# Row factors spread by DMA through DRAM instead of by TensorE, with rows squared earlier, in a hybrid encoder layer

**Trace summary.** How to read it: one execution, slowest core, us unless ns; L and a number is a source line. 1 busy time by engine, 2 the same in 40 slices (tenths; PEclk the granted TensorE clock), 3 DMA queues, 4 the chain that set the end, 5 groups by cost and what they waited for, 6 DMA issues and landing times.

```text
span 882.5 us, 13277 instructions; the slowest of 8 cores (877.5 to 882.5 us)
## 1 busy us (share of the span) xinstructions
PE 830.1 (94%) x4336; PEld 419.0 (47%) x4336; DVE 574.8 (65%) x857; ACT 378.6 (43%) x761; POOL 258.7 (29%) x515
## 2 busy tenths in 40 slices
PE   4989898789999999989999999989999999999993
PEld 1445554354444554554444554554444554554441
DVE  1566464569886636659887556568886554558884
ACT  3344237442336446452336456443335545432331
POOL 0014203113443333212444224222344323312343
PEclk9899899899999999999999999999999999999997
DMA  8857447427784641608695533608496434004584
GB/s 262 268 191 254 164 134 201 136 58 229 239 296 134 191 139 53 191 9 279 195 270 204 172 100 111 187 6 286 155 290 224 144 94 145 1 1 143 171 266 184
DMA packets 44130, 149.51 MB, mean 169 GB/s; under 512 B 5440, under 2 KB 5728, under 8 KB 43936
## 3 DMA queue, kind: packets, MB, share of 16 engines
q1 hardware_dynamic: 34912, 115.37, 43.7%
q0 software_dynamic: 9152, 33.30, 9.5%
HBM read 115.06 MB, written 33.55 MB: 168 GB/s over the span
## 4 chain that ended last, share of the span: by engine, by line
PE 78%; issue 6%; DVE 5%; DMA 4%; POOL 3%; ACT 1%; SPq 1%; DVEq 0%; ACTq 0%; POOLq 0%
PE p_M L513 31%; PE p_M L674 25%; PE p_M L512 10%; PE p_M L593 5%; DMA s_T<-w_out 2%; PE p_M L657 2%; DMA s_E<-identf 1%; PE p_M L610 1%; DVE s_T L929 1%; PE p_M L568 1%; DVE s_T L928 1%; PE p_M L636 1%; PE p_M L545 1%; POOL s_stt L973 1%; POOL s_stt L984 1%
## 5 line engine op out<-in xcount | busy, mean ns | idle before, releaser
L513 PE MATMUL p_M<-s_H,s_wi 128*128 128x512 bf16 x1536 | 353.7, 385 | 1.4 <-DVE s_H L854 1.4
L513 PEld LDWEIGHTS p_M<-s_H,s_wi 128*128 128x128 bf16 x1536 | 150.5, 99 | 184.9 <-issue 10.0
L989 POOL TENSOR_TENSOR s_gu<-s_gu,s_sga 128x512 bf16<-128x512 bf16 x64 | 75.2, 1175 | 245.0 <-ACT s_sga L749 245.0
L782 ACT ACTIVATE s_gv<-p_M 128x512 f32<-128x512 f32 x128 | 75.3, 593 | 156.1 <-PE p_M L674 156.1
L674 PE MATMUL p_M<-s_wo,s_sgb 128*128 128x512 bf16 x512 | 120.9, 379 | 0.0
L674 PE MATMUL p_M<-s_wo,s_gu 128*128 128x512 bf16 x512 | 120.9, 379 | 0.0
L512 PE MATMUL p_M<-s_wi,s_H 128*128 128x512 bf16 x512 | 115.1, 383 | 6.0 <-ACT s_sga L749 4.9
L946 DVE TENSOR_TENSOR s_zt<-p_M,s_postg 128x512 f32<-128x512 f32 x128 | 82.4, 686 | 38.8 <-ACT s_gv L782 37.2
L854 DVE TENSOR_TENSOR s_H<-s_xt,p_M 128x1024 bf16<-128x1024 f32 x64 | 73.9, 1219 | 48.8 <-PE p_M L568 43.4
L884 DVE SCALAR_TENSOR_TENSOR p_M<-p_M,s_cols,s_cst 128x512 f32<-128x512 f32 x64 | 48.1, 751 | 70.8 <-PE p_M L610 70.7
L512 PEld LDWEIGHTS p_M<-s_wi,s_H 128*128 128x128 bf16 x512 | 49.8, 98 | 65.5 <-issue 8.8
(11 more groups left out here) (99 smaller groups left out, 874.3 us busy)
## 6 DMA issues: line engine op xcount, KB each, us to landing
s_xt<-xT SPq DMA_DIRECT2D x64, 512.0 KB, 7.0
s_xs<-x SPq DMA_DIRECT2D x56, 512.0 KB, 7.9
s_he<-x SPq DMA_DIRECT2D x24, 512.0 KB, 6.2
s_ho<-x SPq DMA_DIRECT2D x24, 512.0 KB, 5.8
out<-s_he POOLq DMA_DIRECT2D x24, 512.0 KB, 3.6
out<-s_ho POOLq DMA_DIRECT2D x23, 512.0 KB, 5.2
s_vn<-x SPq DMA_DIRECT2D x16, 512.0 KB, 6.1
out<-s_vn POOLq DMA_DIRECT2D x16, 512.0 KB, 5.2
```

The costliest lines, as they stand in the source:

```text
L513: return h.matmul(pm[:].rearrange("p (a c) -> p a c", a=2), lhsT=wi[:, k, c0 + 128 * j:c0 + 128 * (j + 1)], rhs=halves(Hn[:, k, :]), start ...
L782: h.activation(out=gv[j % 2][:], in_=pM[bank[kind, o, dh]][:], func=AF.Square, scale=1.0 / 32.0, accum_out=col(SSY, 2, o, dh))._wait_ge(mm ...
L989: h.tensor_tensor(out=gus, in0=gus, in1=sga[o % 2][:], op=ALU.mult)._wait_ge(sga_done, o + 1).then_inc(gm_done, 1)
```

**Starting point.**

| | before |
|---|---|
| time, median of 3 | 885.45 us (883.07 to 897.77) |
| time of the profiled execution | 884.04 us |
| its span, slowest core | 882.5 us |
| spans of all cores | 877.5 to 882.5 us |
| mean granted clock of the cores | 0.979 to 0.987 |
| TensorE matmul busy | 830.1 us, 94% |
| VectorE busy | 574.8 us, 65% |
| ScalarE busy | 378.6 us, 43% |
| GpSimd busy | 258.7 us, 29% |
| TensorE's share of the chain that ended last | 78% |

**Reference program.**

```python
def reference(x, pre_g, post_g, w_in, ln_g, ln_b, w_s, b_s, w_f, b_f, w_out):   # x (32, 2048, 1024) f32
    h = rms_norm(x, pre_g)                    # x * rsqrt(mean(x*x) + eps) * g
    p = einsum('bsd,de->bse', h, w_in)        # 1024 -> 2560
    u_a, v_a, g_a, z_b, g_b = split(p, ...)   # 512 each
    a = spatial_gating(gelu(u_a), gelu(v_a), w_s, b_s, ln_g, ln_b) * silu(g_a)
        # u * (W_s layer_norm(v) + b_s), in chunks of 128 rows, 4 heads
    b = fourier_mix(z_b, w_f, b_f) * silu(g_b)
        # Re(FFT over 2048 rows and 128 channels of a group) @ w_f + b_f
    y = einsum('bse,ed->bsd', concatenate([a, b], -1), w_out)
    return x + rms_norm(y, post_g)
```

**Modification.**

- The squares of block m's rows move ahead: the first two of the four come at place 8 of block m - 2's tasks, the other two at the start of block m - 1. Their loads move with them.
- GpSimd's add and power (rp) stand at place 2 of the tasks, and are followed by a DMA of the 512 factors to a small DRAM tensor; at place 4 (rq) a second DMA reads them back, broadcast to all 128 partitions, into an SBUF buffer that the Fourier tiles also use. VectorE's multiplication (h) waits for this DMA and reads SBUF instead of PSUM. TensorE's rb, and the split in two parts, are gone from block 2 on.
- In the last block of a batch h comes at place 6 instead of 8.
- The layer norm takes both statistics of a pair of tiles and then both normalisings.
- The Fourier tiles are spaced by one gb projection each, and three ga projections instead of two stand after the last tile and before B.
- The output projection makes its two halves one after the other, each with a signal of its own. At the very end the last three stores are issued by SyncE and ScalarE instead of GpSimd and SyncE.

```diff
@@ -110,12 +110,15 @@
 
     mixed = four("ga", 0) + four("gb", 1) + four("ga", 1)
     after = {i + 1: [("WZ", i)] for i in range(8)}
-    for i, t in ((2, ("x", 8)), (3, ("x", 9)), (5, ("x", 10)), (6, ("x", 11)), (8, ("rb", 2))):
+    for i, t in ((2, ("x", 8)), (3, ("x", 9)), (5, ("x", 10)), (6, ("x", 11))):
         after[i] = after[i] + [t]
+    after[7] = after[7] + [("rp", 2), ("rq", 2)]
     for i in range(4):
         after.setdefault(8 + i, []).append(("h", 8 + i))
     yield from run(mixed, after)
     yield from z(0) + z(1)
+    yield from some("x", 12, 13)
+    yield from some("xl", 14, 15)
     yield ("const", 0)
     yield from four("gate", 0) + four("gate", 1)
     for b in range(NB):
@@ -128,12 +131,15 @@
             m = n + 1
             at = {4: [("fold", n)]}
             if m < N:
-                at[0] = [("x", 4 * m), ("x", 4 * m + 1), ("xl", 4 * m + 2), ("xl", 4 * m + 3)]
-                at[5] = [("x", 4 * m + 2), ("x", 4 * m + 3)]
-            loads = [("xt", m + 1), ("xl", 4 * m + 4), ("xl", 4 * m + 5)] if m + 1 < N else []
+                at[0] = [("x", 4 * m + 2), ("x", 4 * m + 3)]
+                at[2] = [("rp", m)]
+                at[4] = at.get(4, []) + [("rq", m)]
+            if m + 1 < N:
+                at[0] += some("xl", 4 * m + 4, 4 * m + 5)
+                at[8] = some("x", 4 * m + 4, 4 * m + 5) + some("xl", 4 * m + 6, 4 * m + 7)
+            loads = [("xt", m + 1)] if m + 1 < N else []
             if blk < 3:
                 tasks = v + u + gb + z(n) + ga
-                at[10] = [("rb", m)]
                 for i in range(4):
                     at[11 + i] = [("h", 4 * m + i)]
                 at[15] = loads
@@ -146,19 +152,20 @@
                 t = [tile(b, i) for i in range(5)]
 
                 yield ("fold", n)
-                del at[4]
+                at[4] = [t for t in at.get(4, []) if t[0] != "fold"]
                 tasks = v + u[0:3] + z(n) + [("zN", b)] + u[3:4]
-                tasks += t[0] + gb[0:1] + t[1] + gb[1:3] + t[2] + gb[3:4] + t[3] + ga[0:1] + t[4] + ga[1:3] + [("B", 16 * b + g) for g in range(4)] + ga[3:4] + gate
+                tasks += t[0] + gb[0:1] + t[1] + gb[1:2] + t[2] + gb[2:3] + t[3] + gb[3:4] + t[4] + ga[0:3] + [("B", 16 * b + g) for g in range(4)] + ga[3:4] + gate
                 if m < N:
-                    at[3] = at.pop(5)
-                    at[8] = [("rb", m)] + four("h", m)
-                    at[15] = loads
+                    at[6] = four("h", m)
+                    at[9] = loads
                 at[18] = [("xr", 16 * b + p) for p in range(5)]
             yield from run(tasks, at)
         yield ("xr", 16 * b + 5)
         for p in range(16):
+            if p == 15 and b == NB - 1:
+                yield ("wb", 16 * b + 14)
             yield ("wf", 16 * b + p)
-            if p >= 1:
+            if p >= 1 and (p < 15 or b < NB - 1):
                 yield ("wb", 16 * b + p - 1)
                 if p + 5 < 16:
                     yield ("xr", 16 * b + p + 5)
...
@@ -490,8 +495,10 @@
                         d._wait_ge(mm["gate"], 16 * b + 12 + 4 * (s - 4))
                     d.then_inc(ld_xr[s], 16)
             o = 16 * NB - 1
+            i = out_chunk(14)
+            h.dma_start(out=out_h[NB - 1, i * 128:(i + 1) * 128, :], in_=xr[14 % N_XR])._wait_ge(fin_done, o).then_inc(st_last[2], 16)
             i = out_chunk(15)
-            h.dma_start(out=out_h[NB - 1, i * 128:(i + 1) * 128, 0:512], in_=xr[15 % N_XR][:, 0:512])._wait_ge(fin_done, o + 1).then_inc(st_last, 16)
+            h.dma_start(out=out_h[NB - 1, i * 128:(i + 1) * 128, 0:512], in_=xr[15 % N_XR][:, 0:512])._wait_ge(fin_done, o + 1).then_inc(st_last[0], 16)
 
         @block.tensor
         def _(h):
@@ -550,23 +557,11 @@
                 elif kind == "rb":
 
                     bank_free(kind, o)
-                    if o < 2:
-                        for i in range(4):
-                            m = h.matmul(pM[bank[kind, o, 0]][:, 128 * i:128 * (i + 1)], lhsT=col(RX, 1, 4 * o + i).broadcast_to([128, 128]), rhs=identf,
-                                         start=True, stop=True)
-                            if i == 0:
-                                m._wait_ge(r_done, o + 1)
-                        m.then_inc(mm["rb"], 1)
-                        continue
-                    if o == 2:
-                        h.wait_ge(ld_id, 16)
-                    h.wait_ge(rh_done, rb_count(o))
-                    h.wait_ge(rl_done, rb_count(o))
                     for i in range(4):
-                        for part in range(2):
-                            c = 8 * part + 4 * (o % 2) + i
-                            m = h.matmul(pM[bank[kind, o, 0]][:, 128 * i:128 * (i + 1)], lhsT=rhl[:, c:c + 1].broadcast_to([128, 128]), rhs=ident[:],
-                                         start=part == 0, stop=part == 1)
+                        m = h.matmul(pM[bank[kind, o, 0]][:, 128 * i:128 * (i + 1)], lhsT=col(RX, 1, 4 * o + i).broadcast_to([128, 128]), rhs=identf,
+                                     start=True, stop=True)
+                        if i == 0:
+                            m._wait_ge(r_done, o + 1)
                     m.then_inc(mm["rb"], 1)
                 elif kind == "WZ":
                     if o == 0:
@@ -668,13 +663,13 @@
                     bank_free(kind, o, 1)
                     c = out_chunk(i)
                     ts = slice(c * 128, (c + 1) * 128)
-                    for e in range(8):
-                        lhsT = gu[:, e, ts] if e < 4 else sgb[:, e - 4, ts]
-                        for dh in range(2):
+                    for dh in range(2):
+                        for e in range(8):
+                            lhsT = gu[:, e, ts] if e < 4 else sgb[:, e - 4, ts]
                             m = h.matmul(pM[bank[kind, o, dh]][:], lhsT=lhsT, rhs=wo[:, e, dh * 512:(dh + 1) * 512], start=e == 0, stop=e == 7)
                             if e == 0 and dh == 0 and i % 4 == 0:
                                 m._wait_ge(bo_done, 16 * b + i + 4)
-                    m.then_inc(mm["wf"], 1)
+                        m.then_inc(mm["wf"], 1)
                 elif kind == "const":
                     h.wait_ge(ld_wsT, 16)
                     for var in range(2):
...
@@ -776,20 +771,30 @@
                         if j >= 2:
                             h.wait_ge(sqy_done, j - 1)
                         if o >= 8 and dh == 0:
-                            h.wait_ge(sy_done, o - 7)
+                            h.wait_ge(ty_done, o - 7)
                         if o % 16 == 0 and dh == 0:
                             h.wait_ge(vn_done, 16 * (o // 16) + 16)
                         h.activation(out=gv[j % 2][:], in_=pM[bank[kind, o, dh]][:], func=AF.Square, scale=1.0 / 32.0, accum_out=col(SSY, 2, o, dh)
-                                     )._wait_ge(mm["wf"], o + 1).then_inc(sqy_done, 1)
+                                     )._wait_ge(mm["wf"], 2 * o + dh + 1).then_inc(sqy_done, 1)
+
+            o = 16 * NB - 1
+            s, i = 15 % N_XR, out_chunk(15)
+            h.dma_start(out=out_h[NB - 1, i * 128:(i + 1) * 128, 512:D], in_=xr[s][:, 512:D])._wait_ge(fin_done, o + 2).then_inc(st_last[1], 16)
 
         @block.vector
         def _(h):
             def layer_norm(o):
 
-                n, j = divmod(o, 4)
                 bns = stt[:, BNS + o % 8 * 6:BNS + o % 8 * 6 + 6]
                 h.bn_stats(out=bns, in_=gv[o % 2][:])._wait_ge(gv_done, o + 1).then_inc(bns_done, 1)
                 h.bn_aggr(out=stt[:, MV + o % 8 * 2:MV + o % 8 * 2 + 2], in_=bns)._wait_ge(bns_done, o + 1).then_inc(mv_done, 1)
+                if o % 2 == 1:
+                    normalise(o - 1)
+                    normalise(o)
+
+            def normalise(o):
+
+                n, j = divmod(o, 4)
                 if j == 0 and n >= 2:
                     h.wait_ge(mm["gate"], 4 * (n - 2) + 4)
                     if n >= 4 and n % 4 < 2:
@@ -841,7 +846,7 @@
                 elif kind == "h":
                     n, i = divmod(o, 4)
                     if i == 0:
-                        h.wait_ge(mm["rb"], n + 1)
+                        h.wait_ge(*((mm["rb"], n + 1) if n < 2 else (ld_rf, 16 * (n - 1))))
                         if n >= 2:
                             h.wait_ge(mm["ga"], 4 * (n - 2) + 4)
                             h.wait_ge(mm["v"], 4 * (n - 2) + 4)
@@ -850,7 +855,7 @@
                             h.wait_ge(mm["zN"], n // 4)
                     out = H[n % 2][:, 2 * i:2 * i + 2, :].rearrange("p k (a c) -> p k a c", a=2)[:, :, :, 0:256]
                     in0 = xt[i][:].rearrange("p k (a c) -> p k a c", a=2)
-                    in1 = pM[bank["rb", n, 0]][:].rearrange("p (a c) -> p a c", a=2).unsqueeze(1).broadcast_to([128, 2, 2, 256])
+                    in1 = (pM[bank["rb", n, 0]][:] if n < 2 else E[1][:, 0:512]).rearrange("p (a c) -> p a c", a=2).unsqueeze(1).broadcast_to([128, 2, 2, 256])
```

(51 more changed lines are left out.)

**Forecast.** TensorE was taken to bound the kernel, at 94% of the span. Gains of 12.7 + 6.3 + 2.5 + 1.5 = 23 us, less 1.5 us for the start, gave about 21.5 us off 885.45: 864 us, range 857 to 873.

**After the run.** The kernel now needs 24.3% more time.

The changed kernel takes 1112.47 us (median of 4) against 885.12 us. In two of its four runs one die ran at a lower clock and took longer; the ratio is that of the others (1096.4 and 1100.0 us) to the kernel before: 1.2426, 95% interval 1.2405 to 1.2448. It is 24% slower, where 864 us was forecast.

A forecast was written before the change was run, and what follows sets the result against it.

The forecast's parts named there:

- Two trips of about 3 us each: Row factors to DRAM and back, last block of a batch: about 3 us per transfer, scaling at about the old time.
- In blocks 0 to 2 of a batch they should hide: Both factor DMAs, outside a batch's last block: covered by nine tasks between the first one's issue and the scaling.
- The strongest way to the other side: Factor DMAs take 4 to 5 us each in last blocks, TensorE waits, start loses 3 us: 873 us; within 2% 0.31.
- 12.7 us of waits: TensorE's 5 waits for the row factors it spreads itself: all 12.7 us go.
- 6.3 us of matmuls: TensorE's eight small matmuls spreading the factors, 0.45 us per block over 14 blocks: 6.3 us go.
- 2.5 us at the tiles: TensorE's 2.9 us wait over 4 batches for VectorE's last Fourier tile: one more gate projection covers it, 2.5 us gained.
- 1.5 us at the end: Kernel's last stores: output halves that close one by one and stores on other queues save 1.5 us.
- The start, 1.5 us taken off: Kernel's start: loads are crowded and small transfers queue behind 512 KB ones, costing 1.5 us of the gain.

**Why the prediction was wrong.**

**The main cause.** The change writes the 512 row factors of a block to DRAM as 512 pieces of 4 bytes that lie side by side, and such a store all but stops the core's DMA: behind four of the 14 the core moved 7 to 8 GB/s for 17 to 19 us with 512 KB loads queued, against 163 GB/s on average in the kernel before. GpSimd waited 15.7 us for each of the 14 stores (mean), VectorE 329.1 us in all for the factors, TensorE 101.5 us for scaled rows and 61.9 us for Fourier tiles behind them. Three runs hold it fast. With the same 2 KB written as 128 pieces of 16 bytes the kernel took 897.6 us, 1.7% over before instead of 24% (before took 882.0 us beside these runs). The store alone, added to the kernel before and read by nobody, cost 10.8% (977.9 us). The same unread store with its 4-byte pieces 512 bytes apart cost 0.8% and landed in 2.3 us. So it takes both: 4-byte pieces far apart cost little (0.8%), though they were as many, as small and issued by the same engine, and so did 16-byte pieces side by side in the same 2 KB. The harm came from many 4-byte pieces that share a short stretch of DRAM. How long that stretch is, from which size of a piece on it stops, which part of the memory path holds the loads up, and whether it needs all 8 cores to store at once, no run here tells.

**"Two trips of about 3 us each".** This step failed, and it was the one that all hung on. The figure was taken from stores of 512 KB (3.6 and 5.2 us), on the thought that fewer bytes can't take longer. From the first trip's issue to the start of the load that waits for it, the 14 blocks took 10.4 to 21.1 us (19.8 in the second batch's first block, 336.40 to 356.21); the second trip took 6.7 to 17.7 us, 8.4 in the median. The rows of large stores priced bytes; this store's price lies in its pieces, and the diff showed them: a rearranged view whose last step is 128 elements, with a flag that allows it. The Trainium skill, "DMA: Bandwidth & Descriptors", section "Rules for kernel authors", says that a last dimension that is not contiguous becomes one descriptor per element and should be rearranged; the run with 16-byte pieces agrees with the advice, as it brought the loss from 24% down to 1.7%. The Trainium skill, same page, section "Specifications", says that below 512 bytes a transfer does a read-modify-write. Being under 512 bytes was not enough for the harm here: 4-byte pieces apart landed in 2.3 us and 16-byte pieces side by side in 2.1 us (medians), and only 4-byte pieces side by side did it.

**"In blocks 0 to 2 of a batch they should hide" behind nine tasks.** Failed by size: the two trips together took 27.9 us in the second batch's first block (336.40 to 364.28, where the scaling starts), where nine projections of 1.75 us give 16 us. With the first trip in 16-byte pieces they did hide there: from the first output projection to the last, TensorE no longer waited for scaled rows at all.

**The strongest way to the other side** named trips of 4 to 5 us and 873 us in the end (its own terms, 9 us of waits and 3 us more at the start, give 874 to 876). Its mechanism in the last block of a batch came true (VectorE stood 26.9 us before the scaling, and TensorE 20.7 us for the tiles behind it), but its size was off several times over. It also had the contention the wrong way round: the small transfers were to queue behind the large ones, and in fact loads of 512 KB stood behind the small one, two of them for 17.2 us. The Trainium skill, "DMA: Bandwidth & Descriptors", section "Issuing engines are not separate DMA queues", says that transfers from all issuing engines run on the same 16 DMA engines; the traces agree, as a store issued by GpSimd held up the loads issued by SyncE (7.0 us to landing without it, 18.5 with it, unread).

**TensorE's clock** was not in the sum. After a wait of 13.2 us, 32 matmuls took 9.35 us instead of 7.07; from the first output projection to the last the granted clock was 0.91 instead of 1.00, so TensorE went part of the time at the lower of its levels, 1.2 GHz. TensorE was busy 19.1 us longer there with fewer matmuls.

**The gains, 23 us: 12.7 us of waits, 6.3 us of matmuls, 2.5 us at the tiles, 1.5 us at the end.** They were priced from rows of the kernel before, but added as if nothing would take their place. With the first trip in 16-byte pieces the stretch from the first output projection to the last took 659.0 us against 658.4: the spreading matmuls and the waits for them were gone (5.0 of the 12.7 us that such waits took before stood in this stretch), and TensorE waited 10.2 us in it at the Fourier tiles and the products behind them. In the third batch the rows show why: the second trip still came late in the last block. There the power that makes the row factors and the two trips still stand one after the other on GpSimd:

```profile
589.89 1.21 POOL L980 TENSOR_TENSOR s_stt<-s_stt,s_cols 128x4 f32<-128x4 f32 x1
591.40 0.64 POOL L981 DMA_DIRECT2D rfac<-s_stt  x1 [0.29 <-POOL s_stt L980]
...
595.83 0.59 POOL L988 DMA_DIRECT2D s_E<-rfac  x1 [2.92 <-DMA rfac<-s_stt]
...
603.69 3.50 DVE L859 TENSOR_TENSOR s_H<-s_xt,s_E 128x1024 bf16<-128x1024 f32 x3 [10.20 <-DMA s_E<-rfac]
```

Timelines of GpSimd and VectorE, third batch, first trip in 16-byte pieces: from the power at 589.89 to the scaled rows 13.8 us, of which the second trip (256 KB to 128 partitions) is 7.9 us. The estimate of 3 us was too low for this trip too, even with quiet stores. With the factors spread by TensorE and the rest of the change kept, the kernel took 885.6 us, 0.4% more than the 882.0 us of before beside it: the 2.9 us at the tiles were gained, the waits for the factors stayed at 10.2 us. The end came out as forecast by its issue: the last store was issued 3.2 us after the last matmul (1087.0 to 1090.24) instead of 4.9 us (868.9 to 873.77), 1.6 us gained where 1.5 was forecast. By the span the gain is not a fixed one: from the last matmul to the span's end it is 13.6 us in the kernel before, 7.8 in the changed one, 13.1 with 16-byte pieces and 10.9 with the factors spread by TensorE, so the term is not shown as a gain in time.

**The start, 1.5 us taken off.** Mis-sized. Squares of tiles 12 and 13 now stand before the copy of the gate's weights on ScalarE, and ScalarE waited for their rows; TensorE then waited 26.4 us for that copy in the changed kernel and 11.0 us with 16-byte pieces, and not at all before. ScalarE's timeline in the changed kernel:

```profile
132.23 1.06 ACT L686 ACTIVATE s_xs<-s_xs 128x1024 f32<-128x1024 f32 x1 [23.83 <-DMA s_xs<-x]
...
134.54 1.04 ACT L702 ACTIVATE s_wsTb<-s_gu 128x1024 bf16<-128x1024 f32 x1
```

With 16-byte pieces the first output projection came 15.1 us later than before; with those squares moved back behind the constants 9.0 us later, and the kernel stood 1.0% over before instead of 1.7%. With no trip at all, the factors spread by TensorE and the rest kept, it came 5.0 us later, and TensorE waited 4.5 us for the same copy. So the new order costs about 5 us at the start by itself, and the larger part of the 15.1 comes with the trips, cheap as the first one is; by which wait was not separated.

**What to carry to other kernels.**

Price a DMA by its pieces before its bytes: look at the innermost step on both sides, and at how near to each other the pieces land in DRAM. If a few hundred scalars must go through DRAM, choose the mapping of rows to partitions so that each partition writes its own run; here a changed view of the load and one of the store did that, and took a 24% loss down to 1.7%. When one small transfer looks slow, read what all the others moved during it: a stop in the core's traffic puts the loss on everything, and a store that nobody waits for can cost a good part of what one on the path does (10.8% against 24% here).

**What the runs showed of the hardware.**

- Behind a store of 512 pieces of 4 bytes from 128 partitions to 2 KB of adjacent DRAM the core moved 7 to 8 GB/s for 17 to 19 us, with 512 KB loads queued (four stretches; all 8 cores store so). The same pieces 512 bytes apart, unread, landed in 2.3 us (median), and 128 pieces of 16 bytes side by side in 2.1 us.
- In one such stretch the store's own packets took 1.0% of the 16 engines' time and 28 packets of the waiting loads 47.0%, so the store looks harmless in its own row.
- As an unread store, beside the loads of the kernel before, it landed in 9.1 us (median) and stretched the median landing of the 512 KB loads of transposed rows from 7.0 to 18.5 us.
- A load of 256 KB, one 2 KB row of DRAM to each of 128 partitions, took 5.5 us in the median (3.5 to 7.6) beside this kernel's other loads, with the first trip in 16-byte pieces.
